# Transposes of 32x32 blocks moved from TensorE to VectorE, and the conv branch's tokens gated earlier, in a hybrid decoder layer on eight cores

### Which function is being tuned?

```python
a1, a2 = jnp.split(a_in, 2, axis=-1)
a = a1 * jax.nn.sigmoid(a2)                      # branch A: the gated tokens ("a_tok")
a = causal_dwconv(a, conv_a_w) + conv_a_b        # 31 taps
...
kb = k * beta[..., None]
a = jnp.where(strict, jnp.einsum('bnhid,bnhjd->bnhij', kb, k) * decay, 0.0)
rhs = jnp.concatenate([v * beta[..., None], kb * jnp.exp(gam)[..., None]], axis=-1)
sol = lax.linalg.triangular_solve(a + jnp.eye(C, dtype=f32), rhs, left_side=True,
                                  lower=True, unit_diagonal=True)
```

### Which lines change?

The transposes on TensorE go (`block_diagonals`, `solved_back` and their semaphore `diag_t`), and with them ScalarE's two copies into `lhs`. VectorE does them instead: one stream transpose of 128x1024 from `a_twice` into `lhs` ahead of the substitution, and behind it a copy that reorders `solved` into `prod`, a stream transpose of 128x512, and the copy into `x_c`, now from SBUF in place of PSUM. The transpose into `x0` stays. `a_tok` stands ahead of VectorE's copies into `a_twice`. The transposes of the value tokens wait for `a_ready` (the matrices are taken from PSUM) in place of the copies into `lhs`; the wait for `v_tok` goes into `level_products`.

```diff
@@ TensorE
-            def block_diagonals(part):
-                for col in range(16 * part, 16 * part + 16):
-                    for q in range(4):
-                        at = slice(32 * q, 32 * q + 32)
-                        ins = t.matmul(ps[at, 4 + part, col % 16 * 32:(col % 16 + 1) * 32], a_twice[at, col, :], ident[at, at],
-                                       start=True, stop=True)
-                ins.then_inc(s["diag_t"], 1)
-            def solved_back():
-                pe.wait_ge(s["solved"], 1)
-                pe.wait_ge(s["v_tok"], HEADS)
-                for k in range(16):
-                    for q in range(4):
-                        at = slice(32 * q, 32 * q + 32)
-                        ins = t.matmul(ps[at, 6, k * 32:(k + 1) * 32], solved[at, :, k], ident[at, at], start=True, stop=True)
-                ins.then_inc(s["diag_t"], 1)
             def value_tokens():
                 pe.wait_ge(s["v_silu"], HEADS)
-                pe.wait_ge(s["a_diag"], HEADS + 2)
+                pe.wait_ge(s["a_ready"], HEADS)
...
             with_history(0, a_tok).then_inc(s["branch_tr"], 1)
-            pe.wait_ge(s["a_diag"], HEADS)
-            block_diagonals(0)
             pool_vg(range(2, 5))
-            block_diagonals(1)
             pool_vg(range(5, KT))
             value_tokens()
...
                     pe.wait_ge(*((s["x_q64"], 4 + h + 1) if lv else (s["x0"], 1)))
+                    if lv == 0 and h == 0:
+                        pe.wait_ge(s["v_tok"], HEADS)
...
             pool_weights()
-            solved_back()
             gate_p([3, 4])
@@ ScalarE
-            for n in range(2):
-                act.wait_ge(s["diag_t"], n + 1)
-                copy(lhs[:, n, :], ps[:, 4 + n, :], "a_diag")
@@ VectorE
             dve.wait_ge(s["a2_sig"], 2)
+            v.tensor_tensor(a_tok[:, 0:2 * P], ps[:, 0, 0:2 * P], a_gate[:, 0:2 * P], ALU.mult)
+            v.tensor_tensor(a_tok[:, 2 * P:3 * P], ps[:, 1, 0:P], a_gate[:, 2 * P:3 * P], ALU.mult).then_inc(s["a_tok"], 1)
             for h in range(2, HEADS):
...
-            dve.wait_ge(s["a2_sig"], 2)
-            v.tensor_tensor(a_tok[:, 0:2 * P], ps[:, 0, 0:2 * P], a_gate[:, 0:2 * P], ALU.mult)
-            v.tensor_tensor(a_tok[:, 2 * P:3 * P], ps[:, 1, 0:P], a_gate[:, 2 * P:3 * P], ALU.mult).then_inc(s["a_tok"], 1)
             v_conv(3)
             dve.wait_ge(s["pool_made"], POOL_MADE["x_odd"])
+            dve.wait_ge(s["a_diag"], HEADS)
+            done(v.transpose(lhs[:, :, :].rearrange("p n t -> p (n t)"), sig[:, 0:2, :].rearrange("p n t -> p (n t)")))
             for i in range(31):
-                if i % 16 == 0:
-                    dve.wait_ge(s["a_diag"], HEADS + i // 16 + 1)
...
-                done(ins) if i < 30 else ins.then_inc(s["solved"], 1)
-            dve.wait_ge(s["diag_t"], 3)
-            done(v.tensor_copy(x_c.rearrange("p h c t -> p (h c) t"), ps[:, 6, :].rearrange("p (t m) -> p m t", m=16)))
+                done(ins)
+            dve.sem_inc(s["solved"], 1)
+            done(v.tensor_copy(prod.rearrange("p (k r) -> p k r", r=32), solved.rearrange("p r k -> p k r")))
+            done(v.transpose(solved_t, prod))
+            done(v.tensor_copy(x_c.rearrange("p h c t -> p (h c) t"), solved_t.rearrange("p (t m) -> p m t", m=16)))
             v.transpose(buf[:, 4, HALF:D], buf[:, 4, 0:HALF]).then_inc(s["x0"], 1)
```

More of the change, by code:

```diff
@@ L252, in trunk @@
         solved = buf[:, 4, HALF:D].rearrange("p (r k) -> p r k", k=16)
-        prod = buf[:, 4, D:D + HALF]
+        prod, solved_t = buf[:, 4, D:D + HALF], buf[:, 4, D + HALF:2 * D]
         x_q64 = buf[0:64, 4, D:2 * D].rearrange("p (h c t) -> p h c t", h=HEADS, c=NC)
@@ L286, in trunk @@
                  "k_conv v_conv k_silu k_sq v_silu bd_rows g_step bd_act rows_mm dec_pre "
-                 "dec_ready dec_exp pool_made k_root k_t k_dec gram_mm a_ready a_diag diag_t solved x0 v_t v_tok lv_t "
+                 "dec_ready dec_exp pool_made k_root k_t k_dec gram_mm a_ready a_diag solved x0 v_t v_tok lv_t "
                  "lv_masked lv_p lv_y x_q64_t x_q64 a2_sig a_tok a_feat a_norm a_branch kv_even z_copied "
```

### Where does the old version spend its time?

How to read it: one execution, slowest core, us unless ns; L and a number is a source line. 1 busy time by engine, 2 the same in 40 slices (tenths; PEclk the granted TensorE clock), 3 DMA queues, 4 the chain that set the end, 5 groups by cost and what they waited for, 6 DMA issues and landing times.

```text
span 346.1 us, 5359 instructions; the slowest of 8 cores (340.4 to 346.1 us)
## 1 busy us (share of the span) xinstructions
PE 300.1 (87%) x2239; PEld 159.8 (46%) x2239; DVE 141.5 (41%) x343; ACT 111.8 (32%) x225; POOL 46.2 (13%) x71
## 2 busy tenths in 40 slices
PE   0799999997399999898999899899999999675664
PEld 0488888655256554553555333266643333121111
DVE  0767988978388007857455111032201000000002
ACT  1784174377009555340403512142212112000001
POOL 0000000001000798985000000000000000000000
PEclk9999999999879999999999999999999999999999
DMA  7998999399905999999999999999999999999991
GB/s 168 328 345 269 277 336 347 104 269 331 335 22 202 303 319 339 342 331 349 346 347 344 347 299 304 357 345 336 351 342 347 345 341 340 297 356 342 351 350 41
DMA packets 16008, 105.06 MB, mean 304 GB/s; under 512 B 1904, under 2 KB 2416, under 8 KB 3952
## 3 DMA queue, kind: packets, MB, share of 16 engines
q1 hardware_dynamic: 14832, 101.50, 87.6%
q10 hardware_dynamic: 1152, 3.22, 3.4%
HBM read 104.45 MB, written 0.26 MB: 303 GB/s over the span
## 4 chain that ended last, share of the span: by engine, by line
PE 58%; DMA 23%; DVE 8%; ACT 6%; issue 3%; SPq 1%; DVEq 0%; ACTq 0%
PE ps L361 20%; DMA ring<-wall 20%; PE ps L405 4%; PE ps L400 4%; PE ps L397 4%; DMA buf<-x_t 3%; PE ps L475 3%; PE ps L354 3%; PE ps L850 2%; PE ps L824 2%; PE ps L872 2%; PE ps L483 1%; PE ps L857 1%; PE ps L727 1%; ACT buf L1078 1%
## 5 line engine op out<-in xcount | busy, mean ns | idle before, releaser
L397 PE MATMUL ps<-x_hi,w_hi 128*128 128x512 f32 x64 | 26.5, 414 | 10.8 <-ACT w_hi L960 10.8
L361 PE MATMUL ps<-ring,h_last 128*64 128x512 f32 x128 | 30.3, 599 | 0.0
L361 PE MATMUL ps<-ring,lhs 128*64 128x512 f32 x120 | 27.2, 596 | 0.4 <-DVE lhs L1582 0.4
L1575 DVE TENSOR_TENSOR resid<-resid,ps 128x256 f32<-128x256 f32 x6 | 2.3, 418 | 60.2 <-PE ps L361 60.2
L361 PE MATMUL ps<-ring,buf 128*64 128x512 f32 x72 | 17.4, 604 | 10.8 <-DMA ring<-wall 10.8
L400 PE MATMUL ps<-x_lo,w_hi 128*128 128x512 f32 x64 | 26.1, 409 | 0.1
L950 POOL TENSOR_TENSOR tap_tmp<-a_feat,cols 128x256 f32<-128x256 f32 x31 | 19.6, 632 | 27.2 <-DVE buf L1383 24.8
L952 POOL TENSOR_TENSOR a_conv<-tap_tmp,a_conv 128x256 f32<-128x256 f32 x30 | 22.4, 747 | 2.4
L397 PEld LDWEIGHTS ps<-x_hi,w_hi 128*128 128x128 f32 x64 | 12.5, 196 | 13.9 <-ACT w_hi L960 11.3
L1274 DVE SCALAR_TENSOR_TENSOR buf<-buf,cols 128x509 f32<-128x509 f32 (+2 forms) x24 | 18.4, 765 | 0.9
L960 ACT ACTIVATE buf<-ps 128x512 f32<-128x512 f32 (+1 forms) x16 | 8.5, 541 | 29.0 <-PE ps L354 12.6
(11 more groups left out here) (288 smaller groups left out, 491.1 us busy)
## 6 DMA issues: line engine op xcount, KB each, us to landing
ring<-wall SPq DMA_DIRECT2D x63, 1024.0 KB, 18.9
buf<-wall SPq DMA_DIRECT2D x18, 1024.0 KB, 28.4
late_ring<-wall SPq DMA_DIRECT2D x6, 1024.0 KB, 33.6
rows<-wall SPq DMA_DIRECT2D x3, 1024.0 KB, 32.5
buf<-x_t SPq DMA_DIRECT2D x4, 512.0 KB, 10.7
mem_buf<-wall SPq DMA_DIRECT2D x2, 1024.0 KB, 13.1
rows<-rows_d ACTq DMA_DIRECT2D x1, 1088.0 KB, 15.3
ring<-wall SPq DMA_DIRECT2D x2, 512.0 KB, 8.7
```

The costliest lines, as they stand in the source:

```text
L361: ins = t.matmul(ps[e * 64:e * 64 + 64, bank, :], left, w[:, e * HALF:(e + 1) * HALF], start=first, stop=last)
L397: t.matmul(ps[:, n % HEADS, :], w, x_hi[:, k, :], start=k == 0, stop=False)
```

### What were the times without the change?

| what | value |
|---|---|
| median of 3 runs | 346.77 us (345.69 to 347.79) |
| profiled execution | 348.09 us, span of its slowest core 346.1 us |
| spans of the eight cores | 340.4 to 346.1 us |
| busy share of the span, PE / DVE / ACT / POOL | 87% / 41% / 32% / 13% |
| bytes moved | 105.06 MB, mean 304 GB/s |

### What happened to the run time?

The edit saved 3.0% of the run time.

The changed kernel takes 336.88 us (median of 4 executions: three took 336.02 to 337.37, with a median of 336.40, and one 343.86), the kernel before beside it 347.2 us. The ratio is 0.9701, with a 95% interval of 0.9653 to 0.9749. The prediction was 334.8 us, or 0.9655.

The account below looks back on a forecast made before the run. The weight stream was taken as the bound: of a 12.35 us transfer hole on core 5, 0.4 stays and 12.0 goes. That gave 348.09 - 12.0 = 336.1 us profiled, 346.77 - 12.0 = 334.8 at the median, range 332.8 to 339.5.

Parts of the forecast that it names:

- The stream sets the end: Whole kernel: it ends when the last weights have come in, plus a fixed tail of 3.68 us.
- a_tok: VectorE, ahead of the copies: starts at 83.17, ready at 83.9, so TensorE's wait of 2.46 us goes.
- TensorE's slices: TensorE's `pool_vg`: without `block_diagonals`, two batches of three end at 90.6 and 95.6; value tokens start 12.5 us earlier.
- the pause: TensorE's 5.03 us stop marked "issue" in the first half of `block_diagonals`, read as missing instructions, expected to go whole.
- Rival 1: TensorE still stops 5.03 us between 85.6 and 95.6: 339.8 us, or 337.2 for half a pause; chance 0.14.
- VectorE's chain: VectorE around the substitution: 1.42 us added ahead, 2.8 behind; `x0` at 112.3, covered until `level_products` at 116.9.
- Rival 3: VectorE's chain becomes the bound at `x0`; slower once `level_products` starts after 141.9, 355 at ten times; chance 0.04.
- Back transposes worth nothing: `solved_back` leaving TensorE, 2.02 us, gains nothing at the end, as the transfer queue is deep there.
- The hole: Weight transfers between 90 and 110 us on core 5: 12.35 us lost, 0.4 remaining, so 12.0 us gained.
- I take the same gain off the median: The 12.0 us counted on core 5 of the profiled execution are subtracted from the median, 346.77, giving 334.8.
- cores with a smaller hole would gain less: Sign listed for a right forecast: such cores gain less, so the spans lie closer; no size given.

Follow-up runs that it names:

- the two bursts: Changed kernel with unused products on TensorE where the first half of `block_diagonals` stood: 64 of 32x32, 343.06 us; one of 512 columns and one of 128, 338.73 us.
- the two runs: Changed kernel with more stream transposes of 128x512 on VectorE ahead of `x0`: 14 more, 336.14 us in one execution; 42 more, 355.25 us.
- back_only: Kernel before with only the transposes behind the substitution moved to VectorE (`solved_back` off TensorE): ratio 1.0007 to the kernel before.
- front_and_order: Changed kernel with `solved_back` on TensorE again, keeping the front transposes and the order of `a_tok`: ratio 0.9735 to the kernel before.
- dve_plus_42: Changed kernel with 42 more stream transposes of 128x512 on VectorE ahead of `x0`: 355.25 us, ratio 1.0198 to the kernel before.

### Why was the prediction right?

- *The stream sets the end.* Transfer time lost between 0 and 300 us falls from a mean of 20.3 us per core to 9.1, by 11.2; the eight spans fall from a mean of 343.0 us to 332.6, by 10.4.
- *`a_tok`.* It starts at 83.22, forecast 83.17, and the wait goes. What the order is worth, 2.5 to 2.9 us, was part of the sum and not a term by itself. That the low clock behind this wait goes with it, on five of the eight cores, was not seen, as core 5 does not show it.
- *TensorE's slices.* They start at 84.49, 85.54 and 90.55, and the value tokens at 95.57; forecast were 84.52, 85.6, 90.6 and 95.6. That the pause went whole rested on the reading that it was missing instructions, and the two bursts and the packets bear that out. Rival 1, the pause that stays, falls. One support of that reading was chance: the pause ends as the transfers run empty on core 5, but on core 1 of before it ends at 91.60, with a share of 0.95 from 90 to 92 us. The sentence of the Trainium skill (Runtime: NRT & Kernel Launch, Instruction fetch mechanics) on which rival 1 hung is right in its first half here, blocks of 256; that the end of a block is mostly hidden holds for the slices, and not behind the 117 MATMULs and as many weight loads in 1.2 to 1.8 us, where it cost 1.3 to 5.0 us.
- *VectorE's chain.* The transpose of 128x1024 took 1.23 us (forecast 1.42, bounds 0.71 and 2.84), the four operations behind the steps run from 109.55 to 112.52, 2.97 us (forecast 2.8). `x0` was there at 112.5, and `level_products` ran at 116.52 without waiting (forecast 112.3 and 116.9). Rival 3 put the point from which the delay decides at a start at 141.9, which lies between the two runs: a start at 123.09 costs nothing, and one at 143.35 costs 19 us against the kernel after and 7.3 against the kernel before (355.25 - 347.92). The place was right; the price was not, as a new hole of 17 us was not in it. If the loss grows us for us with the start, the point lies near 136 and not at 141.9, which is an estimate from that one run.
- *Back transposes worth nothing.* `back_only` and `front_and_order` show nothing beyond the noise, from both sides.
- *Which term was mis-sized.* The hole. On the profiled executions the sum was right: 348.09 - 336.02 = 12.1 us against 12.0. At the medians the gain is 347.2 - 336.40 = 10.8 us, by the ratio 10.4. The step "I take the same gain off the median" failed. Its 12.0 us are core 5's, which had the longest pause of the eight (5.03 us; core 1 had 1.28) and one of the two largest holes: between 80 and 120 us the eight cores lost 10.2 to 12.3 us before, 11.2 in the mean, and 0.2 after. So 11.1 us of hole went in the mean, and the spans fell by 10.4. That cores with a smaller hole would gain less was said; the size was not corrected for it. That the profiled executions match to 0.1 us is luck in part: the one before is longer than all four executions beside the result (345.69 to 347.79), the one after the shortest of its three. That the excess before came from the long pause is likely, but no other execution of that kernel has a trace to show it.

### What carries over to other kernels?

Where one stream of weights sets the end, do not add up busy time of engines: add up the transfer time lost in each hole, and ask of each edit which place of the ring it frees earlier and whether the next stage can use it. A burst of small products can be paid in instructions and not in TensorE's time: here 64 of them cost 1.6 us busy and a pause of 1.3 to 5.0 us. Where 32x32 blocks only have to be transposed, VectorE does a whole 128x1024 in one instruction of 1.23 us. And a gain read from the slowest core of a profiled execution holds for that core: look at the other cores, for their clock and for the size of the hole, before it is taken off the median.

### What did the runs show of the hardware?

- That TensorE can run out of instructions was read from one pause before; that it ends 1.0 to 1.5 us after the transfer of one packet of 256, on all 24 cores looked at, was not expected.
- A stream transpose of 128x1024 float32 takes 1.23 us, less than twice the 0.71 of 128x512. The two reordering copies of 128x512 from SBUF take 0.59 and 0.85 us, against 0.69 for the copy from PSUM.
- A wait of 2.46 to 3.02 us for `a_tok` left TensorE's granted clock at 1.00 on three cores of the kernel before, and went with a fall to 0.50 on the other five; 117 small MATMULs behind it took 1.19 us on the three and 1.72 to 1.81 us on the five.
- TensorE's granted clock was 0.50, the level of 1.2 GHz, while it stood still at 120 to 140 us in `dve_plus_42` and in the stretch after; the first twelve MATMULs then took 5.12 us in place of 2.80.
